# Down products of six feed-forward layers by one level of Strassen's algorithm

### Which function is being tuned?

```python
def first_block(...):                      # for each of 2 layers
    h = _layer_norm(DN_ALPHA * h + mixer(h), ...)
    u = jnp.square(jax.nn.relu(h @ mlp_w1[i])) @ mlp_w2[i]
    h = _layer_norm(DN_ALPHA * h + u, ...)
    ...

def swiglu(h, w_gate, w_up, w_down):
    return (jax.nn.silu(h @ w_gate) * (h @ w_up)) @ w_down

def second_block(...):                     # for each of 2 layers
    x = x + 0.5 * rms_norm(swiglu(rms_norm(x, ...), ...), ...)
    x = x + rms_norm(hybrid_mix(rms_norm(x, ...), ...), ...)
    x = x + 0.5 * rms_norm(swiglu(rms_norm(x, ...), ...), ...)
```

### Which lines change?

Two inner tiles and the halves of tokens and columns make a product of 2 x 2 blocks. Before, it takes eight matmuls of 128 x 512; after, seven, each summed over all pairs of tiles in a PSUM bank of its own. VectorE works out four sums of weight blocks for each pair (`down_sums`, 128 x 512 each), and GpSimd four sums of blocks of the inner tiles (`pool_ffn`, 128 x 128 each); both have four buffers (`HELD`). All inner tiles are worked out first and kept, in pairs; the down products follow. At the end of the layer VectorE joins the seven banks into the four quarters of the output. For the last four pairs (`TAIL`) the products are ordered by kind, so that the first half of the tokens is ready ahead of the second. The weights are stored in the new order, and the loops over hidden tiles are written out.

```diff
-LEAD, TAIL = {False: 4, True: 3}, 5
+LEAD, TAIL, HELD = 4, 4, 4
...
+        self.regions = flat(self.psum[:, :, :]).rearrange("p (r s c) -> p r s c", r=4, s=8)
+        self.x_sums = flat(self.cat).rearrange("p (b s c) -> p b s c", b=HELD, s=4)
+        self.shared, self.upper, self.lower = flat(self.hid), flat(self.hid_act), flat(self.rstd)
+        self.copied = flat(self.std)
...
-def pe_ffn_tok(k, pe, w, tiles, gated, held, n_in, n_out, early, src, turn_out=True):
...
+def down_sums(k, b, eng, fn, p, done):
+    i = fn.jobs + p
+    s = b.sums[:, i % HELD, :, :]
+    if p >= HELD:
+        eng.wait_ge(k.job_done, fn.job0 + i - HELD + 1)
+    b11, b12, b21, b22 = unit_halves(k, eng, fn, i)
+    eng.tensor_tensor(s[:, 0, :], b12, b11, ALU.subtract)
+    eng.tensor_tensor(s[:, 2, :], b22, b12, ALU.subtract)
+    eng.drain()
+    eng.tensor_tensor(s[:, 1, :], b22, s[:, 0, :], ALU.subtract)
+    eng.drain()
+    eng.tensor_tensor(s[:, 3, :], s[:, 1, :], b21, ALU.subtract).then_inc(done, 1)
+def pe_ffn(k, b, pe, w, fn, n_in, n_out, early, src, turn_out=True):
+    assert w.n["unit"] == fn.units, (w.n["unit"], fn.units)
+    low, high = half(0), half(1)
+    def lead_done(j, last):
+        if j % fn.ins == fn.ins - 1:
+            last.then_inc(k.pre_ready, 1)
+    pe_lead(k, pe, w, [k.bank(4 + f)[:, j, :] for f in range(LEAD) for j in range(fn.ins)], n_in, early, src, lead_done)
+    for i in range(fn.jobs):
+        a, c = pe_take(k, pe, w, P), pe_take(k, pe, w, P)
+        if i == 2:
+            pe.wait_ge(k.hid_ready, fn.hid0 + LEAD)
+        if i >= HELD:
+            pe.wait_ge(k.hid_ready, fn.hid0 + LEAD + 2 * ((i - HELD) // fn.ins) + 2)
+        out = k.regions[:, i % 4, 0:4, :].rearrange("p (f h) c -> p f (h c)", f=2)
+        for j in range(KD):
+            last = pe.matmul(out[:, 0, :], a[:, j, :], k.h[:, j, :], start=(j == 0), stop=(j == KD - 1),
+                             skip_group_check=True)
+            if j == 0:
+                pe_hand_back(k, w, last)
+        for j in range(KD):
+            last = pe.matmul(out[:, 1, :], c[:, j, :], k.h[:, j, :], start=(j == 0), stop=(j == KD - 1),
+                             skip_group_check=True)
+        last.then_inc(k.job_done, 1)
+        w.owed += 2
+    units = {}
+    def take(p):
+        pe.wait_ge(*fn.summed(k, fn.jobs + p))
+        pe.wait_ge(k.hid_summed, fn.down0 + p + 1)
+        units[p] = pe_take(k, pe, w), pe_take(k, pe, w)
+    def part(name, p):
+        (a, c), s, x = units[p], b.sums[:, (fn.jobs + p) % HELD, :, :], k.x_sums[:, p % HELD, :, :]
+        f1, f2 = b.hid_all[:, 2 * p, :], b.hid_all[:, 2 * p + 1, :]
+        bank, lhs, rhs = {
+            1: (4, f1[:, low], a[:, 0:512]), 2: (0, f2[:, low], c[:, 0:512]), 3: (1, x[:, 3, :], c[:, 512:1024]),
+            4: (2, f2[:, high], s[:, 3, :]), 5: (6, x[:, 0, :], s[:, 0, :]), 6: (5, x[:, 1, :], s[:, 1, :]),
+            7: (3, x[:, 2, :], s[:, 2, :])}[name]
+        return pe.matmul(k.psum[:, bank, :], lhs, rhs, start=(p == 0), stop=(p == fn.downs - 1), skip_group_check=True)
+    pe.wait_ge(k.hid_ready, fn.hid0 + fn.tiles - 2)
+    for p in range(2):
+        take(p)
+        for name in (1, 6, 5):
+            last = part(name, p)
+            if p == 0 and name == 1:
+                pe_hand_back(k, w, last)
+    pe.wait_ge(k.hid_ready, fn.hid0 + fn.tiles)
+    for p in range(2):
+        part(2, p)
+        part(3, p).then_inc(k.freed, 2)
+        part(7, p)
+        part(4, p).then_inc(k.job_done, 1)
+    for p in range(2, fn.downs - TAIL):
+        take(p)
+        part(1, p)
+        part(2, p)
+        part(3, p).then_inc(k.freed, 2)
+        part(6, p)
+        part(5, p)
+        part(7, p)
+        part(4, p).then_inc(k.job_done, 1)
+    last_pairs = range(fn.downs - TAIL, fn.downs)
+    for p in last_pairs:
+        take(p)
+        last = part(1, p)
+    last.then_inc(k.part_done, 1)
+    for name in (6, 5):
+        for p in last_pairs:
+            last = part(name, p)
+        last.then_inc(k.part_done, 1)
+    for p in last_pairs:
+        last = part(2, p)
+    last.then_inc(k.part_done, 1)
+    for p in last_pairs:
+        last = part(3, p)
+        if p < fn.downs - 1:
+            last.then_inc(k.freed, 2)
+    last.then_inc(k.part_done, 1)
+    for p in last_pairs:
+        last = part(7, p)
+        if p == last_pairs[0]:
+            last.then_inc(k.freed, 2)
+    last.then_inc(k.part_done, 1)
+    for p in last_pairs:
+        if p == fn.downs - 1 and turn_out:
+            pe_turn_h(k, pe, n_out, 0, k.h_tok)
+        part(4, p).then_inc(k.job_done, 1)
+def act_ffn(k, act, fn):
...
+    for q in range(fn.pairs):
+        i = q * fn.ins
+        act.wait_ge(k.job_done, fn.job0 + i + 1)
+        if q >= 1:
+            act.wait_ge(k.hid_ready, fn.hid0 + LEAD + 2 * (q - 1))
+        act.activation(k.silu[q % 2].rearrange("p (s c) -> p s c", c=P), k.regions[:, i % 4, 0:4, :],
+                       ACT.Silu if fn.gated else ACT.Relu).then_inc(k.silu_ready, 1)
+    act.wait_ge(k.part_done, 6 * fn.n + 1)
+    act.activation(k.copied, k.psum[:, 4, :], ACT.Copy).then_inc(k.part_copied, 1)
+def dve_ffn(k, b, dve, fn):
...
+    down = 0
+    for q in range(fn.pairs):
+        f, i = LEAD + 2 * q, q * fn.ins
+        ahead = (q + 1) * fn.ins + HELD
+        dve.wait_ge(k.job_done, fn.job0 + i + fn.ins)
+        dve.wait_ge(k.silu_ready, fn.silu0 + q + 1)
+        dve.tensor_tensor(b.hid_all[:, f:f + 2, :].rearrange("p n (h c) -> p (n h) c", c=P),
+                          k.silu[q % 2].rearrange("p (s c) -> p s c", c=P),
+                          k.regions[:, (i + fn.ins - 1) % 4, 0:4, :], ALU.mult).then_inc(k.hid_ready, 2)
+        while down < ahead - fn.jobs:
+            down_sums(k, b, dve, fn, down, k.dve_summed)
+            down += 1
+    for p in range(down, fn.downs):
+        down_sums(k, b, dve, fn, p, k.dve_summed)
+def dve_join_first(k, dve, fn):
+    at = 6 * fn.n
+    dve.wait_ge(k.part_copied, fn.n + 1)
+    dve.wait_ge(k.part_done, at + 2)
+    dve.tensor_tensor(k.shared, k.copied, k.psum[:, 5, :], ALU.add)
+    dve.wait_ge(k.part_done, at + 3)
+    dve.drain()
+    dve.tensor_tensor(k.lower, k.shared, k.psum[:, 6, :], ALU.add)
+    dve.wait_ge(k.part_done, at + 4)
+    dve.tensor_tensor(k.psum[:, 0, :], k.copied, k.psum[:, 0, :], ALU.add)
+    dve.drain()
+    dve.wait_ge(k.part_done, at + 5)
+    dve.tensor_tensor(k.psum[:, 1, :], k.lower, k.psum[:, 1, :], ALU.add).then_inc(k.y_done, 1)
+    dve.drain()
+def dve_join_middle(k, dve, fn):
+    dve.wait_ge(k.part_done, 6 * fn.n + 6)
+    dve.tensor_tensor(k.upper, k.shared, k.psum[:, 3, :], ALU.add)
+    dve.drain()
+    dve.tensor_tensor(k.psum[:, 3, :], k.upper, k.psum[:, 6, :], ALU.add).then_inc(k.parts_free, 1)
+def dve_join_last(k, dve, fn):
+    dve.wait_ge(k.job_done, fn.job0 + fn.jobs + fn.downs)
+    dve.tensor_tensor(k.psum[:, 2, :], k.upper, k.psum[:, 2, :], ALU.subtract).then_inc(k.y_done, 1)
+    dve.drain()
...
 def dve_boundary(k, s, dve, n, gain, meanwhile=None, ffn=None):
...
     for tt in range(2):
+        if ffn is not None:
+            (dve_join_last if tt else dve_join_first)(k, dve, ffn)
...
         dve.tensor_tensor(k.x_tok[:, tt, :], k.x_tok[:, tt, :], s.scaled, ALU.add).then_inc(s.x_new, 1)
+        if ffn is not None and tt == 0:
+            dve_join_middle(k, dve, ffn)
...
 def tail_tensor(k, f, pe, w, layer):
...
+    pe.wait_ge(k.parts_free, layer + 1)
...
 def ffn_units(ins, down):
...
+    out = [a[f] for f in range(LEAD) for a in ins]
+    out += [a[f + i] for f in range(LEAD, len(d), 2) for a in ins for i in range(2)]
+    return out + list(d)
```

`pool_ffn`, per pair of tiles:

```diff
+        pool.tensor_tensor(x[:, 0, :], f1[:, high], f2[:, high], ALU.add)
+        pool.tensor_tensor(x[:, 2, :], f1[:, low], f1[:, high], ALU.subtract)
+        pool.drain()
+        pool.tensor_tensor(x[:, 1, :], x[:, 0, :], f1[:, low], ALU.subtract)
+        pool.drain()
+        pool.tensor_tensor(x[:, 3, :], f2[:, low], x[:, 1, :], ALU.subtract).then_inc(k.hid_summed, 1)
```

More of the change, by code:

```diff
@@ L38 @@
 UNITS2 += PAD2
+EVEN_UNITS, ODD_UNITS, TAIL_UNITS = 39, 29, 2 * FF1 + KD + 2
+FIRST_UNITS = EVEN_UNITS + ODD_UNITS + 2 * TAIL_UNITS
+FFN_UNITS = (EVEN_UNITS, EVEN_UNITS + TAIL_UNITS + ODD_UNITS,
+             *(FIRST_UNITS + l * UNITS2 + n * (3 * FF2 + PROJ2 + KD) for l in range(LAYERS) for n in range(2)))
 SCW, CMW = 3, 31
@@ L89 @@
 COLC, NCOLC = columns(CONST)
-PER_LAYER = {"unit": UNITS2, "hidden": 2 * FF2, "proj": PROJ2, "even": (PROJ2 + 1) // 2, "odd": PROJ2 // 2}
+PER_LAYER = {"unit": UNITS2, "proj": PROJ2, "even": (PROJ2 + 1) // 2, "odd": PROJ2 // 2}
 class Steps:
@@ L122, in __init__, with value @@
         self.n = {k: 0 for k in PER_LAYER}
-        self.layer, self.turn, self.per_turn = None, None, {}
         self.owed = 0
[L126 to L132, removed]
-    def filled(self):
[L136 to L158, removed]
+    def value(self, what, more=0):
+        return self.n[what] + more
+    def filled(self):
```

(140 more changed lines are left out.)

### What did one profiled run look like?

One profiled execution on the slowest core, in us unless ns is written; L12 is line 12 of the kernel. 1 busy time (PEld: TensorE's weight loads), 2 busy tenths in 40 slices (PEclk: granted clock), 3 DMA queues, 4 the chain that ended last, 5 costly groups with the idle time before them and its releaser, 6 DMA issues.

```text
span 2154.4 us, 25011 instructions
## 1 busy us (share of the span) xinstructions
PE 2125.4 (99%) x9640; PEld 1554.9 (72%) x9640; DVE 462.4 (21%) x1053; ACT 346.2 (16%) x794; POOL 154.3 (7%) x161
## 2 busy tenths in 40 slices
PE   8999999999999999999999999999999999999998
PEld 6876666668766666777778867777777778777776
DVE  4344000124520002100026530000200027430001
ACT  2232000012310001200024410000100025310001
POOL 0000100000120001000003500000000005300000
PEclk9999999999999999999999989999999999999999
DMA  7422544443154444544444125444744444034443
GB/s 307 132 69 91 183 151 151 149 145 118 40 194 151 153 152 140 163 150 156 150 135 155 40 79 172 152 153 137 236 154 150 153 146 138 11 118 165 154 148 117
DMA packets 82882, 304.75 MB, mean 141 GB/s; under 512 B 9264, under 2 KB 9392, under 8 KB 82416
## 3 DMA queue, kind: packets, MB, share of 16 engines
q1 hardware_dynamic: 80496, 294.93, 41.4%
q0 software_dynamic: 2304, 8.65, 1.1%
HBM read 302.23 MB, written 1.05 MB: 141 GB/s over the span
## 4 chain that ended last, share of the span: by engine, by line
PE 96%; DVE 2%; ACT 1%; DMA 0%; issue 0%; DVEq 0%; POOL 0%; ACTq 0%; SPq 0%
PE psum L249 42%; PE psum L381 24%; PE psum L648 7%; PE psum L1590 6%; PE psum L2139 4%; PE psum L322 4%; PE psum L309 3%; PE psum L333 2%; PE psum L1449 1%; PE psum L290 1%; PE psum L2514 1%; PE psum L1527 0%; DMA ring<-in_weights 0%; DVE h L1184 0%; DVE tmp L1184 0%
## 5 line engine op out<-in xcount | busy, mean ns | idle before, releaser
L249 PE MATMUL psum<-h,ring 128*128 128x256 f32 x4192 | 930.3, 380 | 7.1 <-DMA ring<-in_weights 7.1
L249 PEld LDWEIGHTS psum<-h,ring 128*128 128x128 f32 x4192 | 798.8, 191 | 165.5 <-issue 64.3
L381 PE MATMUL psum<-ring,hid 128*128 128x512 f32 x816 | 366.9, 593 | 0.0
L381 PEld LDWEIGHTS psum<-ring,hid 128*128 128x128 f32 x816 | 155.3, 190 | 151.4 <-issue 146.2
L434 ACT ACTIVATE hid_act<-psum 128x256 f32<-128x256 f32 x152 | 58.2, 383 | 1140.8 <-PE psum L249 1086.3
L451 DVE TENSOR_TENSOR hid<-psum,hid_act 128x256 f32<-128x256 f32 x102 | 43.3, 425 | 879.6 <-ACT hid_act L434 879.6
L381 PE MATMUL psum<-ring,space 128*128 128x512 f32 x400 | 175.5, 593 | 0.0
L381 PEld LDWEIGHTS psum<-ring,space 128*128 128x128 f32 x400 | 75.3, 190 | 85.2 <-issue 83.1
L309 PEld LDWEIGHTS psum<-h,ring 128*128 128x128 f32 x704 | 80.5, 192 | 4.1 <-issue 2.9
L309 PE MATMUL psum<-h,ring 128*128 128x128 f32 x704 | 81.7, 276 | 0.0
L322 PE MATMUL psum<-h,ring 128*128 128x128 f32 x704 | 80.1, 275 | 0.0
(11 more groups left out here) (353 smaller groups left out, 1400.0 us busy)
## 6 DMA issues: line engine op xcount, KB each, us to landing
ring<-in_weights SPq DMA_DIRECT2D x552, 512.0 KB, 3.4
space<-in_rows POOLq DMA_DIRECT2D x8, 512.0 KB, 8.9
space<-in_gains POOLq DMA_DIRECT2D x6, 512.0 KB, 4.5
const<-in_consts SPq DMA_DIRECT2D x1, 1493.0 KB, 11.2
h<-in_x SPq DMA_DIRECT2D x1, 1024.0 KB, 5.0
x<-in_x_tok SPq DMA_DIRECT2D x1, 1024.0 KB, 15.8
out<-x SPq DMA_DIRECT2D x2, 512.0 KB, 2.7
space<-in_params POOLq DMA_DIRECT2D x2, 509.5 KB, 8.4
```

Source lines behind the costliest of these rows:

```text
L249: last = pe.matmul(out, unit[:, i, :], rhs[:, i, :], start=(i == 0), stop=(i == KD - 1), skip_group_check=True)
L381: last = pe.matmul(k.psum[:, 2 * tt + b, :], hidden_tile(k, held, f, tiles, gated)[:, half(tt)], unit[:, b * 512:b * 512 + 512], start=(f ...
```

### How fast was the old version?

| | before |
|---|---|
| median of 3 runs | 2155.99 us (2155.35 to 2159.62) |
| profiled execution, span | 2154.4 us |
| TensorE matmul busy | 2125.4 us (99%) |
| TensorE weight load busy | 1554.9 us (72%) |
| VectorE busy | 462.4 us (21%) |
| ScalarE busy | 346.2 us (16%) |
| GpSimd busy | 154.3 us (7%) |
| DMA, mean over the span | 141 GB/s |

### What did the forecast say?

TensorE was taken to bound the kernel: 65 us saved by 76 fewer matmuls, less 19 us (about 7, 5, 5 and a few for handovers), left 46 us gained. Forecast 2110 us, 2097 to 2130 us 8 times in 10.

### Did it help?

New time over old: 0.9784, so faster.

The changed kernel takes 2111.51 us (median of 4 runs, 2110.9 to 2112.11). The kernel before, run beside it, takes 2157.19 us (median of 4). The ratio is 0.9784, with a 95% interval of 0.977 to 0.9798 (the two medians alone give 0.979). The profiled executions span 2154.44 us before and 2110.18 us after: 44.3 us less.

A forecast was written before the change was run, and what follows sets the result against it.

The forecast's parts named there:

- 76 matmuls fewer: Down products: seven matmuls of eight stay, at 0.85 us each, so 65 us come off the path.
- wait for the last pair's sums: Tail of each layer: buffer free 2.55 us before TensorE asks; 0.3 to 2.3 us in six layers, about 7 us.
- wait for the turned first half: Layer ends: three layers' wait of 1.07 us grows to about 2.7 us, 5 us more in all.
- second half a join later: Layer ends: the second half starts a join later, 0.8 us in six layers, 5 us.
- handovers: Unplaced allowance of a few us, within the 19 us taken off the 65 us.
- TensorE bounds the down products: Whole kernel: TensorE's matmuls make 96% of the chain, the down products 24% of the span, 517 us.
- the sums hide under 6.0 us a pair: Down products: VectorE's sums take 2.8 to 4.9 us, GpSimd's under 3.1 us, beside TensorE's 6.0 us a pair.
- The forecast's way to a slower kernel: Down products: VectorE's sums at 7 us a pair cost 76 x 1 us, about 2186 us; slower given 0.05.
- GpSimd's four are half as wide, so under 3.1 us: GpSimd's sums per pair: half as wide as operations that take 0.78 us, so they fit beside TensorE.
- the chain 7.9 us long: First half's chain in three layers: 1.07 us wait after eight matmuls (6.8 us); seven (5.95 us) now stand against it.
- Nothing else moves: Rest of the program: no term given; weights, input products and activations were said to stay, only reordered.

### Why the time fell, and which steps of the forecast held

The main cause: the down products are bound by TensorE, and seven matmuls of 128x512 do the work of eight. That is 76 matmuls of 0.858 us, 65.2 us. It is shown from two sides. With an eighth matmul per pair put back into an unused bank and all else kept, the six feed-forward stages grew by 65.2 us, and the kernel took 2176.39 us in place of 2111.51. With the new order alone and eight plain products, nothing was gained (2164.87 us against 2156.75 us before). The net gain is 45.7 us, because some 20 us went elsewhere: about 15 us at the ends of the layers, and about 5 us in the mixers.

| step of the forecast | forecast, us | measured, us |
|---|---|---|
| 76 matmuls fewer | -65 | -65.2 |
| wait for the last pair's sums, six layers | +7 | +8.2 |
| wait for the turned first half, three layers | +5 | +4.4 |
| second half a join later, six layers | +5 | +1.8 |
| handovers | +2 | +1.2 (laid to a fourth lead tile in four gated layers) |
| mixers, without the second half's waits | 0 | +5.1 |
| sum | -46 | -44.5 |

The measured terms are taken from the stages of the profiled executions, whose spans differ by 44.3 us. The first is what the eighth matmul cost when put back, the second what went when the last pair was asked for later, and the handovers are the busy time that eight plain products in the new order add in the gated layers. The total (2110 us forecast, 2111.51 us measured) came out closer than its steps did, and that is luck: the second half's term was 3.2 us too large, the mixers were 5.1 us more than nothing.

- *TensorE bounds the down products, and the sums hide under 6.0 us a pair.* Held. VectorE's four sums take 3.27 us a pair beside GpSimd. The forecast's way to a slower kernel was VectorE at 7 us a pair, and 2186 us. With the sums worked out twice, VectorE took only 6.2 us a pair and the kernel, in its one run, 2185.73 us; that the two times agree is chance. The cliff lies nearer to TensorE's pace than the forecast had it. The tail asks for four pairs within three matmuls' time, so a lag of VectorE comes out there as waits (50 us more), and at those waits the granted clock fell, and TensorE was busy 22.3 us longer.
- *The last pair's buffer comes free three matmuls before its sums are asked for.* Held as a mechanism. With the last pair asked for later, all six feed-forward stages together were 8.2 us shorter. But it was laid to VectorE; it is GpSimd whose sums come last. The step "GpSimd's four are half as wide, so under 3.1 us" failed: they took 3.55 us, since GpSimd's operations beside VectorE's sums take 1.5 to 2.1 times their time alone (2.0 us for the set). With GpSimd's sums made earlier, the wait fell from 1.15 to 0.34 us, and VectorE's set from 3.27 to 2.83 us. The forecast's 7 us came out near 8.2 in part by luck, as its range for one layer ran from 0.3 to 2.3 us.
- *Three layers already wait 1.07 us for the turned first half.* This step failed. In the kernel before, the first half's turn did not wait. All three waits are the second half's, inside the lead of the stage behind: 1.38 us in each of two mixers, and 0.4 us in the first gated layer. The forecast spread 3.2 us over the wrong place and so made the chain 7.9 us long; it is 6.8 us (from the first square at 1104.08 to the turn at 1110.85), just covered by eight matmuls (6.9 us). With the join it is 7.4 us (1076.44 to 1083.88) against seven matmuls (6.0 us): a wait of 1.45 to 1.47 us where there was none. The increase, 4.4 us in three layers, came out near the forecast of 5 by luck.
- *The second half starts a join later in six layers: 5 us.* This step failed in size. The join costs only where nothing stands ahead of the second half's use: 0.52 us in each of two mixers, and 0.7 us at the end of the program. Behind the other three layers TensorE has other products to do, and no wait for the second half is added.
- *Nothing else moves* (the forecast has no term for the rest of the program). This step failed. The mixer stages, which the change doesn't touch, took 6.1 us more in the profiled execution. TensorE is busy 3.2 us longer in the second mixer and 2.7 us in the last, where the granted clock is 0.97 for 0.99 and 0.96 for 0.98: more of the stage ran at the lower of the two levels, 1.2 GHz against 2.4. The two second-half waits add 1.04 us, and a wait of 0.8 us in the last mixer is gone. In each of the five other kernels tried, all of them in the new order and one of them with plain products, the profiled mixers were 3.9 to 10.9 us longer than in the kernel before; so it is no cost of Strassen's products alone. Executions of one and the same kernel differ too: the kernel before took about 2156 us at a granted clock of 0.988 and about 2160 us at 0.986, and its profiled execution is of the first kind. So part of the 5.1 us may be which execution was profiled. What sets where those stretches fall was not tried and stays open.

### What carries over to other kernels?

When one engine is at 99% in a stage and another idles, trading its work for sums on the idle engines can pay: here it paid in full within the stages (65.2 us), and their ends took about 15 us back. Each of the idle engines has to stay under the first one's pace, measured with both running (3.27 us against 6.0 did, 6.2 did not). Count the tail by itself, since there the buffers hid nothing any more. Before a wait in a table is charged to a place, find it in the timeline: which half, which stage. And sum a change's gain by stages, since parts of the program that it does not touch can move by some us (6.1 us here).

### What did the runs show of the hardware?

VectorE's sums and GpSimd's sums, both with inputs in SBUF, slow each other. Minimum, median and maximum of GpSimd's first sum (128x128) in the changed kernel, in ns:

```profile
L581 POOL TENSOR_TENSOR cat<-space x76: 449/959/967, 229.4 to 2076.7; 128x128 f32<-128x128 f32 x76
```

The 24 short ones (0.45 us) ran while VectorE did no sums, the 52 long ones (0.96 us) beside them. VectorE's second sum takes 0.68 us alone and 0.94 us beside GpSimd. The Trainium skill, page "SBUF — State Buffer", section "SBUF: two separate sides", says that VectorE with two SBUF inputs and GpSimd reading SBUF take one shared pair of ports by an exclusive lock, the later of the two waiting for all of the other's instruction. By that rule, as an estimate, GpSimd's 0.45 us may grow by up to the 0.69 us of one of VectorE's sums, and the trace agrees: it grows by 0.51 us.

A wait of 1.15 us at the tail left TensorE's granted clock in the first feed-forward stage at 1.00. With the sums worked out twice, two waits of 3.9 and 4.5 us stand there (ahead of 397.82 and 403.46), and the clock fell to the lower level, 1.2 GHz. The stretch before the tail and one in it, in the columns of the stages (length, then busy us and instructions of TensorE, its weight loads, VectorE, ScalarE and GpSimd, then granted clock, share of DMA, GB/s):

```profile
372.00:392.00 20.00, 20.00 (x48) 8.82 (x47) 18.80 (x27) 0.00 (x0) 8.97 (x12) 1.00 0.54 191
...
400.00:408.00 8.00, 4.54 (x6) 1.96 (x7) 3.19 (x5) 0.69 (x2) 0.00 (x0) 0.50 0.00 0
```

The tails of the other five layers show the same, and the six feed-forward stages come to 0.96 to 0.98.
